# The projection of the memory moves from the end of the cached-page stage to its beginning

## The chip, the cores and the metric

The kernel runs on one core of one Trainium2 chip. The metric is the device time of one execution, in microseconds (us). Three runs of the kernel before gave 5818.49, 5828.3 and 5833.71 us; their median is 5828.3 us.

A core has five engines that run side by side, each through its own list of instructions, strictly in order: TensorE (PE in the profile; its weight loads are PEld), VectorE (DVE), ScalarE (ACT), GpSimd (POOL) and SyncE (SP, which here only issues transfers). ACT and POOL issue transfers too. An engine that waits for a semaphore holds up everything that stands behind the wait in its list.

## What is computed

One layer of a hybrid decoder, in fp32, for a prompt of 2048 tokens and for 8 sequences of 4 new tokens each with 8192 cached tokens. The parts that matter here:

```python
mk, mv = mem_project(mem_prompt, norm_mem_kv[l], mem_wk[l], mem_wv[l])
xp, ... = trunk_layer(xp, mk, mv, ...)                 # the prompt
xs, ... = trunk_layer(xs, cache_mem_k[l], ...)         # the 8 sequences, diff attention over cached pages

def mem_project(mem, g, wk, wv):                       # 256 memory tokens x 1024, weights 1024 x 512
    m = rmsnorm(mem, g)
    return ((m @ wk)..., (m @ wv)...)

def trunk_layer(x, mem_k, mem_v, ...):
    cols = rmsnorm(x) @ w_in
    o_a = gdn_mixer(...)        # gated delta rule, a recurrence over the tokens
    o_b = attn_fn(...)          # prompt: causal; sequences: over 64 cached pages of 128 tokens each
    o_c = rwkv7_mixer(...)      # RWKV-7, a recurrence over the tokens
    x = x + concat([o_a, o_b, o_c]) @ w_out
    x = x + mem_attend(rmsnorm(x), mem_k, mem_v, wq, wo)
    x = x + conv_ffn(...)
```

The projected memory, mk and mv, is an output, and the prompt's memory attention reads it in a later stage. It depends on inputs alone.

## The kernel before

`build` (from line 3924) opens one stage after the other. The stage of the cached pages (lines 4138 to 4182) is a block in which every engine runs two lists that are woven into one.

**The pages.** `paged_lanes` (line 1078) holds the attention of the 8 sequences. It has 162 slots. Slot 0 loads the first six groups of four pages of keys; slot 1 + 16b + k works on group k of sequence b. For b from 0 to 7 it turns a group of keys over on PE (8 transposes, line 1213), copies them out of PSUM on ACT (L1342) and DVE (L1401), and scores every fourth slot (L1223, 8 matmuls). For b from 1 to 8 it also does the softmax and the product with the values (L1254, L1274) of the sequence before. So slots 1 to 16 only turn and score, slots 17 to 128 do both, slots 129 to 144 only finish sequence 7, slots 145 to 160 are empty but for one small product, and slot 161 does the last norm (L1317). SP issues three of the four key pages of each group, ACT the fourth; the values come through POOL, ACT and SP.

**The other list.** It also has 162 slots, made of three parts that share three PSUM banks and one stretch of SBUF: `gdn_lanes` (D, line 2956; 3 tiles of 128 tokens, 24 slots each), `rwkv_lanes` (R, line 2534; 3 tiles, 25 slots each) and `memory_project_lanes` (W, line 1511; 15 slots). In D and R each tile is a chain: "pre" to "X0" or "RV" prepare the chunk; Y1 W1 ... Y5 W5 invert a triangular matrix in five levels (PE L2523, ACT, PE L2529 and L2530, DVE); KS SA OD, twice, carry the state over two chunks (L2692, L2699, L2708 to L2712 in R); "post" norms the output on DVE, and "back" turns it and SP stores it. W loads two tiles of the memory (L1532), norms them on ACT (L1549 to L1555), turns them on PE (L1567), and multiplies eight blocks of weights of 512 KB each (loads L1528, matmuls L1578 and L1582), which DVE copies out; SP stores the two results (L1540, L1541).

**What sets the order.** `weave` puts the slots of its lists in the order of their share of the whole. Both have 162, so slot n of the pages is followed by slot n of the other list, on every engine. `in_turn` joins the parts of the other list: before the first slot of the next part, each engine waits until the part before has stored its results. D is first (slots 0 to 71), then R (72 to 146), then W (147 to 161). A third list on SP, `states`, issues small loads for later stages. The stage after this one begins when every engine is through.

Of the kernel before, what the change touches and what calls it, by code (L numbers as in the profile page):

```python
# [41 lines left out]
LEAD = 3  # L42
# [194 lines left out]
def weave(*lanes):  # L237
    order = sorted(((i + 0.5) / n, j) for j, (_, n) in enumerate(lanes) for i in range(n))
    for _, j in order:
        next(lanes[j][0])  # L240
    for lane, _ in lanes:
        for _ in lane:
            raise ValueError("a lane has more slots than it says")
# [1267 lines left out]
def memory_project_lanes(nc, st, pr, C, gains):  # L1511
    L = Lanes()
# [7 lines left out]
    squared, logged, rooted, scaled, turned, placed, done, kept, stored = (  # L1520
        st.sem("w_" + s) for s in ("squared", "logged", "rooted", "scaled", "turned", "placed", "done", "kept", "stored"))
# [84 lines left out]
    def pool_lane(pool):  # L1606
        for _ in plan:
            yield

    L.sp, L.pe, L.act, L.dve, L.pool = sp_lane, pe_lane, act_lane, dve_lane, pool_lane  # L1610
    return L

# [20 lines left out]
def in_turn(eng, one, done, two):  # L1633
    yield from one
    for sem, n in done:
        eng.wait_ge(sem, n)
    yield from two
# [2286 lines left out]
def build(nc, ins, outs, upto=99):  # L3924
    pr = Prog(nc, ins, outs)
# [10 lines left out]
    with Stage(nc) as st:  # L3936
# [4 lines left out]
        g_mix, g_mem, g_ffn, g_kv = (st.sb(n, [P, KD]) for n in ("g_mix", "g_mem", "g_ffn", "g_kv"))  # L3941
# [17 lines left out]
        with Stage(nc) as ds:  # L3959
            ones_half, g_sub = ds.sb("ones_half", [P, P]), ds.sb("g_sub", [P, 1])  # L3960
            C = Consts()
# [17 lines left out]
            A_, C = C, Consts()  # L3979
# [14 lines left out]
            with Stage(nc) as fs:  # L3994
# [3 lines left out]
                with Stage(nc) as olds:  # L3998
# [15 lines left out]
                    with Stage(nc) as ls:  # L4014
# [5 lines left out]
                        with nc.Block() as block:  # L4020
                            @block.tensor
                            def _(pe):
                                for j, (src, dst) in enumerate(jobs):
                                    if j >= 4:
                                        pe.wait_ge(kept, j - 3)
                                    n, m = src.shape
                                    r = slice(0, n) if j < 9 else slice(32, 32 + n)
                                    pe.transpose(tp[j % 4][0:m, 0:n], src, pr.ident[r, r]).then_inc(turned, 1)
# [33 lines left out]
                with Stage(nc) as ws:  # L4062
                    D_ = prompt_lanes(nc, ws, pr, A_, qT, kT, v)
# [27 lines left out]
            with Stage(nc) as ms:  # L4091
# [8 lines left out]
                two = (slice(0, HD), slice(HD, P))  # L4100
                with Stage(nc) as es:
                    arrived, z = es.sem("arrived"), es.sem("z")
                    with nc.Block() as block:
# [7 lines left out]
                        def _(dve):  # L4111
# [21 lines left out]
                loads = [(t[:, :], ins[x][0:NS, 0:NS]) for t, x in  # L4133
                         ((quad, "c_quad"), (qstrict, "c_quad_strict"), (qincl, "c_quad_incl"))]
# [3 lines left out]
                with Stage(nc) as ps:  # L4138
                    K_ = paged_lanes(nc, ps, pr, A_)
                    banks = [ps.ps(f"shared{j}", [P, 512]) for j in range(3)]  # L4140
                    with Shared(ps, banks) as gs:
                        D_ = gdn_lanes(nc, gs, pr, S_g, C, 0, LEAD)
                    with Shared(ps, banks) as rs_:
                        R_ = rwkv_lanes(nc, rs_, pr, S_r, C, 0, LEAD)
                    with Shared(ps, banks) as ms_:
                        W_ = memory_project_lanes(nc, ms_, pr, C, g_kv)
                    loads_in, r_in = ps.sem("loads_in"), ps.sem("r_in")
                    done = ((D_.stored, 16 * LEAD), (r_in, 16 * len(r_loads)))
                    n_slots = D_.slots + R_.slots + W_.slots
                    last = ((R_.stored, 16 * LEAD),)  # L4150
                    turns = lambda eng, one, two, three: (
                        in_turn(eng, in_turn(eng, one(eng), done, two(eng)), last, three(eng)), n_slots)

                    def states(sp):
                        for dst, src in r_loads:
                            sp.dma_start(dst, src).then_inc(r_in, 16)
                        for dst, src in loads:
                            sp.dma_start(dst, src).then_inc(loads_in, 16)
                            yield
                        sp.wait_ge(loads_in, 16 * len(loads))  # L4160

                    with nc.Block() as block:
                        @block.sync
                        def _(sp):
                            weave((K_.sp(sp), K_.slots), turns(sp, D_.sp, R_.sp, W_.sp), (states(sp), len(loads)))

                        @block.tensor
                        def _(pe):
                            weave((K_.pe(pe), K_.slots), turns(pe, D_.pe, R_.pe, W_.pe))

                        @block.scalar
                        def _(act):
                            act.preload_act_table_set("natural_log_exp_and_others")
                            weave((K_.act(act), K_.slots), turns(act, D_.act, R_.act, W_.act))

                        @block.vector
                        def _(dve):
                            weave((K_.dve(dve), K_.slots), turns(dve, D_.dve, R_.dve, W_.dve))

                        @block.gpsimd  # L4180
                        def _(pool):
                            weave((K_.pool(pool), K_.slots), turns(pool, D_.pool, R_.pool, W_.pool))
                levels = ss.sb("levels", [P, 7, P])
                T_s = ss.sb("T_s", [P, NB, 3, HD])
                f_rows_old = ss.sb("f_rows_old", [NB * 2, D_FF])
# [4 lines left out]
                with Stage(nc) as wst:  # L4190
# [10 lines left out]
                    def state_out(sp):  # L4201
                        for b in range(NB):
                            for hh in range(2):
# [4 lines left out]
                                loads=[(levels[:, :, :], ins["c_levels"])])  # L4208
# [11 lines left out]
                                last=((state_kept, 16 * 2 * NB),))  # L4220
                ss.__exit__(None, None, None)
                pr.y_p, pr.y_s = outs[0][0], outs[1].rearrange("b q d -> (b q) d")
                with Stage(nc) as ls:
# [9 lines left out]
                    banks = [ls.ps(f"bank{j}", [P, 512]) for j in range(6)]  # L4233
                    with Shared(ls, banks) as first:
                        D_ = gdn_lanes(nc, first, pr, S_g, C, LEAD, TILES - LEAD)
                        R_ = rwkv_lanes(nc, first, pr, S_r, C, LEAD, TILES - LEAD)
# [113 lines left out]
```

## Time and profile before

| | us |
|---|---|
| Median of the three runs | 5828.3 |
| Profiled execution, first to last instruction | 5822.6 |
| Stage of the cached pages: page table load to the first transfer of the next stage | 1351.9 to 2085.4 |
| of it W alone, first load to last matmul | 2016.1 to 2073.8 |

Over the whole span PE is busy 90%, DVE 40%, ACT 26%, POOL 12%. These are averages over stages with different limits; the stage in question is 734 us of the 5823 and has to be read by itself. In the profile a line such as L1401 is a line of the kernel; a time in a timeline is counted from the span's first instruction; PEclk is the share of TensorE's full clock (2.4 GHz) that was granted, where 0.5 is its lower level (1.2 GHz).

### The profile page before, as it was taken

Reading aid. Unit: us, or ns where it says so; the run is one execution under the profiler, and the core shown is the slowest. Engines: PE = TensorE matmul, PEld = TensorE weight load, DVE = VectorE, ACT = ScalarE, POOL = GpSimd, SP = SyncE. Lnnn points to the kernel's source line nnn. Section 1 sums busy time; section 2 is a strip of 40 time slices with the busy share of each in tenths; the row PEclk is TensorE's granted clock in tenths of the full one; section 3 lists DMA queues with packets and bytes.
Section 4 is the critical chain, followed back from the end, with each engine's and each line's share of the span. In section 5 each row is a group of like instructions: output and inputs, shape, how many; then the busy total and the mean of one; then the engine's idle time right before and its main releaser. Section 6 shows DMA issues by size and latency. Waiting matters only on the chain. (4 is left out here: it accounts for less than half of the span.)

```text
span 5822.6 us, 91930 instructions
## 1 busy us (share of the span) xinstructions
PE 5259.4 (90%) x35274; PEld 3280.5 (56%) x35274; DVE 2325.3 (40%) x5433; ACT 1496.9 (26%) x3423; POOL 715.4 (12%) x935
## 2 busy tenths in 40 slices
PE   8989999996778667899989999989999899989998
PEld 5644445554556555666656555565555655656554
DVE  1156655543445423453434343353433534221222
ACT  3235443331222201221222221222212222112111
POOL 0012221111322201110101101011001100010000
PEclk9989999997889867799998999999999899997998
DMA  3110111104878523022231222312223122241332
GB/s 99 48 31 32 33 34 34 35 31 148 245 229 252 145 40 95 27 86 73 82 89 43 80 76 83 101 42 80 81 78 111 40 73 75 74 133 51 89 89 64
DMA packets 747337, 487.66 MB, mean 84 GB/s; under 512 B 78191, under 2 KB 728431, under 8 KB 746868
## 3 DMA queue, kind: packets, MB, share of 16 engines
q1 hardware_dynamic: 674134, 384.95, 23.2%
q10 hardware_dynamic: 60480, 63.27, 3.4%
q0 software_dynamic: 12288, 33.57, 1.9%
q8 instruction: 281, 4.60, 0.3%
q14 instruction: 154, 1.26, 0.1%
HBM read 432.57 MB, written 49.09 MB: 83 GB/s over the span
## 5 line engine op out<-in xcount | busy, mean ns | idle before, releaser
L3493 PE MATMUL s_f_b<-s_f_h,s_f_W 128*128 128x416 f32 (+2 forms) x4480 | 1645.3, 523 | 26.2 <-DMA s_f_h<-o_t 16.9
L3493 PEld LDWEIGHTS s_f_b<-s_f_h,s_f_W 128*128 128x128 f32 x4480 | 847.7, 193 | 708.1 <-issue 589.4
L3551 PE MATMUL s_f_b<-s_f_a,s_f_W 128*128 128x416 f32 (+2 forms) x1760 | 640.1, 520 | 0.1
L539 PE MATMUL s_p_acc<-s_hT,s_p_W 128*128 128x416 f32 x1600 | 625.6, 538 | 6.9 <-DMA s_p_W<-in_w_in_dram 6.9
L3551 PEld LDWEIGHTS s_f_b<-s_f_a,s_f_W 128*128 128x128 f32 x1760 | 331.1, 191 | 266.6 <-issue 221.8
L539 PEld LDWEIGHTS s_p_acc<-s_hT,s_p_W 128*128 128x128 f32 x1600 | 299.7, 196 | 285.0 <-issue 268.3
L3751 DVE TENSOR_TENSOR s_f_xT<-s_f_xT,s_f_b 128x416 f32<-128x416 f32 (+2 forms) x160 | 93.6, 586 | 598.2 <-PE s_f_b L3551 533.1
L928 ACT ACTIVATE s_prob<-s_s_ps,s_ntop 128x512 f32<-128x512 f32 (+3 forms) x320 | 196.4, 619 | 367.9 <-DVE s_ntop L979 367.8
L3772 POOL TENSOR_TENSOR s_f_ex<-s_f_ex,s_f_mix 128x416 f32<-128x416 f32 (+2 forms) x105 | 112.1, 1068 | 1357.8 <-ACT s_f_mix L3580 1357.4
L3623 ACT ACTIVATE s_f_raw<-s_f_b 128x416 f32<-128x416 f32 (+2 forms) x110 | 56.9, 517 | 770.4 <-PE s_f_b L3493 770.4
L976 DVE TENSOR_REDUCE s_ntop<-s_s_ps 128x2 f32<-128x1024 f32 (+3 forms) x160 | 169.8, 1061 | 62.0 <-PE s_s_ps L876 59.8
L1213 PE MATMUL s_tp<-s_ident,s_K 128*128 128x128 f32 x1024 | 156.6, 300 | 32.6 <-DMA s_K<-in_cache_diff_k_dram 20.6
L3684 DVE TENSOR_SCALAR s_f_mix<-s_f_raw,s_f_taps,s_f_bias 128x416 f32<-128x416 f32 (+1 forms) x110 | 57.4, 522 | 314.7 <-ACT s_f_raw_s L3626 169.5
L3633 ACT ACTIVATE s_f_val<-s_f_b 128x416 f32<-128x416 f32 (+2 forms) x110 | 56.8, 516 | 457.4 <-PE s_f_b L3493 453.3
L1187 POOL DMA_DIRECT2D s_V<-in_cache_diff_v_dram x256 | 138.8, 542 | 276.1 <-issue 273.2
L876 PE MATMUL s_s_ps<-s_kT,s_qT 32*128 32x512 f32 (+3 forms) x640 | 163.0, 586 | 0.0
L1213 PEld LDWEIGHTS s_tp<-s_ident,s_K 128*128 128x128 f32 x1024 | 124.5, 153 | 52.3 <-issue 40.0
L1056 POOL TENSOR_SCALAR s_prob<-s_prob,s_alpha 128x512 f32<-128x512 f32 (+3 forms) x160 | 103.2, 660 | 277.1 <-DVE s_alpha L1006 274.3
L3542 PE MATMUL s_f_b<-s_f_a,s_f_W 128*128 128x416 f32 (+2 forms) x320 | 127.2, 552 | 0.9 <-DVE s_f_a L3742 0.9
L3580 ACT ACTIVATE s_f_mix<-s_f_xT 128x416 f32<-128x416 f32 (+2 forms) x105 | 57.6, 551 | 271.9 <-DVE s_f_xT L3751 270.8
L3236 DVE TENSOR_TENSOR s_g_sq<-s_g_sq,s_bank 128x384 f32<-128x384 f32 x52 | 28.8, 554 | 246.0 <-PE s_bank L2530 246.0
L1401 DVE COPY s_kT<-s_tp 128x512 f32<-128x512 f32 x128 | 88.1, 688 | 89.2 <-PE s_tp L1213 88.2
(787 smaller groups left out, 7912.2 us busy)
## 6 DMA issues: line engine op xcount, KB each, us to landing
s_f_W<-in_ffn_w_in_dram SPq DMA_DIRECT2D x220, 512.0 KB, 3.8
s_K<-in_cache_diff_k_dram SPq DMA_DIRECT2D x384, 128.0 KB, 3.3
s_f_W<-in_ffn_w_out_dram SPq DMA_DIRECT2D x80, 448.0 KB, 3.8
s_V<-in_cache_diff_v_dram POOLq DMA_DIRECT2D x256, 128.0 KB, 3.8
s_V<-in_cache_diff_v_dram ACTq DMA_DIRECT2D x192, 128.0 KB, 3.6
cols_t<-s_p_out ACTq DMA_DIRECT2D x100, 208.0 KB, 1.9
s_f_W<-in_w_out_dram SPq DMA_DIRECT2D x40, 512.0 KB, 4.6
s_f_W<-in_ffn_w_out_dram SPq DMA_DIRECT2D x40, 512.0 KB, 4.1
```

The source lines that it names most:

```text
L539: mm = pe.matmul(self.acc[n % 2][:, 0:CH], self.W[:, u, k, :], self.hT[:, k, c * CH:(c + 1) * CH], start=(k == 0), stop=(k == KD - 1))
L876: mm = pe.matmul(s_ps[hh][:, m, 0:wd], qT[r:r + 32, b, i * P:(i + 1) * P], kT[r:r + 32, b, 512 * c:512 * c + wd], start=True, stop=True)
L928: e = act.activation(prob[:, slot(n, c), r, 0:wd], s_ps[hh][:, m, 0:wd], ACT.Exp, scale=scale, bias=ntop[:, u, c, r:r + 1], accum_out=den[ ...
L976: dve.tensor_reduce(ntop[:, u, c, 2 * hh:2 * hh + 2], s_ps[hh][:, :, 0:wd], AX.X, ALU.max)\
L1056: m = pool.tensor_scalar(prob[:, k, 2 * hh + 1, 0:wd], prob[:, k, 2 * hh + 1, 0:wd], alpha[:, n % 2, c, 2 * hh + 1:2 * hh + 2], 1.0, ALU.m ...
L1187: pool.dma_start(V_[:, g % VG, i, :], vp[page_of(pool, g, i)].rearrange("a p h d -> p (a h d)"))\
L1213: mm = pe.transpose(dst[:, i, :], K[:, g % KG, i, h * P:(h + 1) * P], pr.ident[:, :])
L3493: mm = pe.matmul(bank(u)[:, 0:G], w[:, k, :], h[:, k, 0:G], start=(k == 0), stop=(k == KD - 1 and kind != "op"))
L3542: mm = pe.matmul(bank(u)[:, 0:G], w[:, k, :], qT[:, k, 0:G], start=(k == 0), stop=(k == MH - 1))
L3551: mm = pe.matmul(bank(u)[:, 0:G], w[:, k, :], a[:, f % NA, 0:G], start=(k == 0), stop=(k == len(part) - 1))
L3751: dve.tensor_tensor(xT[:, m, 0:G], xT[:, m, 0:G], bank(u)[:, 0:G], ALU.add).then_inc(E.sem[kind + "k"], 1)
L3772: pool.tensor_tensor(acc[:, 0:GROUPS[c]], acc[:, 0:GROUPS[c]], sq[:, m % 2, 0:GROUPS[c]], ALU.add).then_inc(E.sem["add"], 1)
```

## The change

W becomes the first part of the other list, D the second and R the third. W now has slots 0 to 14, D 15 to 86, R 87 to 161. The waits between the parts follow: D's first slot waits for W's stores (`projected`), R's first slot for D's stores and for R's constants as before. Nothing is added or dropped in the work itself. `memory_project_lanes` hands out its semaphore `stored`, and the memory of the three parts is opened in the new order, at the same place.

```diff
@@ memory_project_lanes
+    L.stored = stored
     L.sp, L.pe, L.act, L.dve, L.pool = sp_lane, pe_lane, act_lane, dve_lane, pool_lane
@@ build
                     banks = [ps.ps(f"shared{j}", [P, 512]) for j in range(3)]
+                    with Shared(ps, banks) as ms_:
+                        W_ = memory_project_lanes(nc, ms_, pr, C, g_kv)
                     with Shared(ps, banks) as gs:
                         D_ = gdn_lanes(nc, gs, pr, S_g, C, 0, LEAD)
                     with Shared(ps, banks) as rs_:
                         R_ = rwkv_lanes(nc, rs_, pr, S_r, C, 0, LEAD)
-                    with Shared(ps, banks) as ms_:
-                        W_ = memory_project_lanes(nc, ms_, pr, C, g_kv)
                     loads_in, r_in = ps.sem("loads_in"), ps.sem("r_in")
+                    projected = ((W_.stored, 32),)
                     done = ((D_.stored, 16 * LEAD), (r_in, 16 * len(r_loads)))
-                    n_slots = D_.slots + R_.slots + W_.slots
-                    last = ((R_.stored, 16 * LEAD),)
+                    n_slots = W_.slots + D_.slots + R_.slots
                     turns = lambda eng, one, two, three: (
-                        in_turn(eng, in_turn(eng, one(eng), done, two(eng)), last, three(eng)), n_slots)
+                        in_turn(eng, in_turn(eng, one(eng), projected, two(eng)), done, three(eng)), n_slots)
...
-                            weave((K_.sp(sp), K_.slots), turns(sp, D_.sp, R_.sp, W_.sp), (states(sp), len(loads)))
+                            weave((K_.sp(sp), K_.slots), turns(sp, W_.sp, D_.sp, R_.sp), (states(sp), len(loads)))
...
-                            weave((K_.pe(pe), K_.slots), turns(pe, D_.pe, R_.pe, W_.pe))
+                            weave((K_.pe(pe), K_.slots), turns(pe, W_.pe, D_.pe, R_.pe))
```

ACT, DVE and POOL change in the same way. A line number after the edit is one higher than before.

PE at the beginning of the stage, before: groups of keys (s_K) stand between the steps of D's first tile (s_g_...).

```order
L1213 MATMUL s_tp<-s_ident,s_K 128x128 x8
L3025 MATMUL s_shared<-s_g_sq,s_ones_half 128x384 x2
L3030 MATMUL s_shared<-s_g_g,s_incl 64x6 x2
L3033 MATMUL s_shared<-s_g_g,s_ones 64x6 x2
L3035 MATMUL s_shared<-s_g_g,s_chunk 128x6 x2
L3039 MATMUL s_shared<-s_ident,s_g_cq 128x128 x3
L1213 MATMUL s_tp<-s_ident,s_K 128x128 x16
```

PE at the same place now, slots 5 to 7: the last transposes of the memory (s_w_x), then the first block of weights (s_w_W, with the turned memory s_w_mT).

```order
L1567 MATMUL s_shared<-s_ident,s_w_x 128x128 x4
L1213 MATMUL s_tp<-s_ident,s_K 128x128 x8
L1223 MATMUL s_s_ps<-s_kT,s_qd 32x512 x8
L1578 MATMUL s_shared<-s_w_W,s_w_mT 128x128 x16
L1582 MATMUL s_shared<-s_w_mT,s_w_W 128x256 x8
L1213 MATMUL s_tp<-s_ident,s_K 128x128 x8
```

The blocks of weights stand between the first 16 groups of keys, one to a group.

PE where W ends and D begins now, slots 13 to 16: the last block, the groups 13 to 15 of sequence 0, and D's first step (L3026, with its inputs s_g_sq).

```order
L1578 MATMUL s_shared<-s_w_W,s_w_mT 128x128 x16
L1213 MATMUL s_tp<-s_ident,s_K 128x128 x8
L1223 MATMUL s_s_ps<-s_kT,s_qd 32x512 x8
L1213 MATMUL s_tp<-s_ident,s_K 128x128 x16
L3026 MATMUL s_shared<-s_g_sq,s_ones_half 128x384 x2
```

D's first step, which followed the first group of keys, follows the sixteenth.

PE near the end of the stage, before: R's third tile goes from its last level into the first of its two state steps, with products of the last sequence's values (s_V) between.

```order
L2523 MATMUL s_shared<-s_r_rs,s_r_ep 64x64 x12
L2530 MATMUL s_shared<-s_r_Dx,s_r_kp 64x64 x12
L2692 MATMUL s_shared<-s_S_r,s_r_KR 64x64 x12
L1274 MATMUL s_o_ps<-s_V,s_PT 32x256 x16
L2699 MATMUL s_shared<-s_r_rhs,s_r_Dx 64x64 x6
L2708 MATMUL s_shared<-s_r_Bt,s_r_APb 64x64 x6
```

The same piece of R's third tile now.

```order
L2524 MATMUL s_shared<-s_r_rs,s_r_ep 64x64 x12
L2531 MATMUL s_shared<-s_r_Dx,s_r_kp 64x64 x12
L2693 MATMUL s_shared<-s_S_r,s_r_KR 64x64 x12
L2700 MATMUL s_shared<-s_r_rhs,s_r_Dx 64x64 x6
L2709 MATMUL s_shared<-s_r_Bt,s_r_APb 64x64 x6
```

Of the pages nothing stands there any more: they have run out, and R's last 17 slots are alone on the engines, where W's 15 were.

## Rows read from the trace of the kernel before

**Rows 1.** The page's first line: the span.
```profile
span 5822.6 us, 91930 instructions
```

**Rows 2.** Engines by stretch: from:to, length, busy us of each, PEclk, DMA share, GB/s.
```profile
1380.80:1434.60 53.80, 45.10 (x638) 34.65 (x638) 24.73 (x47) 15.74 (x30) 18.33 (x26) 0.87 0.75 224
1434.60:1952.00 517.40, 416.56 (x5011) 294.13 (x5011) 255.79 (x546) 143.39 (x271) 151.13 (x250) 0.89 0.76 230
1952.00:2005.90 53.90, 40.73 (x652) 30.75 (x646) 16.38 (x40) 8.34 (x16) 18.58 (x32) 0.84 0.51 148
...
2029.10:2073.60 44.50, 44.39 (x320) 42.77 (x321) 4.43 (x12) 0.00 (x0) 0.00 (x0) 0.95 0.21 62
...
1985.50:1999.00 13.50, 11.26 (x101) 8.36 (x96) 2.71 (x8) 0.48 (x1) 1.61 (x3) 0.50 0.26 80
```

**Rows 3.** Line L1401 by stretch: DVE busy us (copies of turned keys), PEclk, DMA share.
```profile
1478.20:1546.60 68.40, 10.31 (x15) 0.90 0.83 254
...
1881.30:1952.00 70.70, 10.29 (x15) 0.93 0.64 185
```

**Rows 4.** Timeline, beginning of the stage: start, us, engine, instruction, [idle before <-what ended it].
```profile
1354.22 19.48 SPq L1150 DMA_DIRECT2D s_K<-in_cache_diff_k_dram  x18
...
1373.74 0.43 SPq L2999 DMA_DIRECT2D s_g_cq<-cols_t  x1
...
1380.82 0.69 DVE L1401 COPY s_kT<-s_tp 128x512 f32<-128x512 f32 x1
...
1386.58 0.69 DVE L1401 COPY s_kT<-s_tp 128x512 f32<-128x512 f32 x1 [0.35 <-PE s_tp L1213]
...
1389.70 1.09 PE L1213 MATMUL s_tp<-s_ident,s_K 128*128 128x128 f32 x8
```

**Rows 5.** Timeline, end of the stage: W, its last store, the next stage's first transfer.
```profile
2016.11 0.34 SPq L1532 DMA_DIRECT2D s_w_x<-in_mem_prompt_dram  x1
...
2020.64 1.06 ACT L1549 ACTIVATE s_w_kr<-s_w_x 128x1024 f32<-128x1024 f32 x1 [6.71 <-DMA s_w_x<-in_mem_prompt_dram]
...
2023.68 1.94 PE L1567 MATMUL s_shared<-s_ident,s_w_x 128*128 128x128 f32 x8 [10.27 <-ACT s_w_x L1555]
...
2075.84 0.47 SPq L1541 DMA_DIRECT2D out_dram<-s_mV  x1
...
2085.42 0.35 SPq L685 DMA_DIRECT2D s_levels<-in_c_levels_dram  x1
```

**Rows 6.** Tile views of s_w_W, then s_mV: time from issue to landing.
```profile
DMA to landing us min/median/max: 3.8/4.0/9.1
...
DMA to landing us min/median/max: 3.8/3.8/3.8
```

**Rows 7.** Timeline, R's third tile: a score, levels, state steps, start of "post".
```profile
1954.03 1.92 PE L1223 MATMUL s_s_ps<-s_kT,s_qd 128*32 128x512 f32 x16
...
1972.41 0.92 PE L2523 MATMUL s_shared<-s_r_rs,s_r_G 64*64 64x64 f32 x24 [0.31 <-DVE s_r_Dx L2795]
...
1976.36 0.55 DVE L2795 TENSOR_TENSOR s_r_Dx<-s_r_Dx,s_shared 128x384 f32<-128x384 f32 x1
...
1977.81 0.92 PE L2523 MATMUL s_shared<-s_r_rs,s_r_ep 64*64 64x64 f32 x24
...
1980.88 0.92 PE L2692 MATMUL s_shared<-s_S_r,s_r_KR 64*64 64x64 f32 x24 [0.66 <-DVE s_r_Dx L2795]
...
1981.85 0.61 DVE L2888 TENSOR_TENSOR s_r_rhs<-s_r_rhs,s_shared 64x192 f32<-64x192 f32 x2 [1.02 <-PE s_shared L2692]
...
1987.07 1.54 PE L2699 MATMUL s_shared<-s_r_rhs,s_r_Dx 64*64 64x64 f32 x12
...
1995.24 1.55 PE L2692 MATMUL s_shared<-s_S_r,s_r_KR 64*64 64x64 f32 x24 [1.67 <-DVE s_S_r L2795]
...
2000.15 0.91 PE L2699 MATMUL s_shared<-s_r_rhs,s_r_Dx 64*64 64x64 f32 x12
...
2005.92 0.54 DVE L2908 TENSOR_REDUCE s_r_om<-s_r_o 128x6 f32<-128x384 f32 x1
```

More of the change, by code:

```diff
@@ L4173, in _ @@
                             act.preload_act_table_set("natural_log_exp_and_others")
-                            weave((K_.act(act), K_.slots), turns(act, D_.act, R_.act, W_.act))
+                            weave((K_.act(act), K_.slots), turns(act, W_.act, D_.act, R_.act))
                         @block.vector
                         def _(dve):
-                            weave((K_.dve(dve), K_.slots), turns(dve, D_.dve, R_.dve, W_.dve))
+                            weave((K_.dve(dve), K_.slots), turns(dve, W_.dve, D_.dve, R_.dve))
                         @block.gpsimd
                         def _(pool):
-                            weave((K_.pool(pool), K_.slots), turns(pool, D_.pool, R_.pool, W_.pool))
+                            weave((K_.pool(pool), K_.slots), turns(pool, W_.pool, D_.pool, R_.pool))
                 levels = ss.sb("levels", [P, 7, P])
```

## The prediction

> **What bounds the kernel now.** The page gives the span, 5822.6 us [rows 1], 5.7 us less than the median of the runs, 5828.3; I add the sum to the median. I read the busy time by stretch first, because the edit touches one stage of 734 us. From slot 17 of the pages to slot 128 PE is busy 416.6 of 517.4 us, 81%, and no other engine comes near; in the first 16 slots it is 45.1 of 53.8 [rows 2]. That is an engine with short waits, so there work that is added to PE shows nearly in full. The reader is to see then how the two ends of the stage differ. W, alone, keeps PE busy 44.4 of 44.5 us at a clock of 0.95 [rows 2]: nothing lies beside it, but PE loses nothing either. The timeline of the end gives what surrounds it: the first load of W is issued at 2016.11, when R's store has landed, and the last store at 2075.84 [rows 5]. Last I read the timeline of R's third tile for what a recurrence costs by itself [rows 7].
>
> **The change part by part.** I count in the stage's own slots; each term is a difference of the time at which the next stage can start.
>
> 1. The end loses W: from 2016.11 to the landing of its last store, 2075.84 + 3.8 [rows 5, 6] = 2079.6. That is -63.5 us.
>
> 2. The beginning gains W. SP's 18 key pages end at 1373.7 [rows 4], and W's first load takes the place of D's. From the issue to ACT's first instruction it took 2020.64 - 2016.11 = 4.5, and from there to the transposes 3.0 [rows 5]: 1381.3, with one key copy on ACT (I take DVE's 0.69, rows 4) 1382. Slots 2 to 5 each turn one group of keys (1.94 for eight transposes at the lower clock, rows 5) and half as many transposes of the memory: 2.9 each, 11.6 in all, 1393.6; the second memory tile's 3.0 on ACT lies beside them. Slots 6 to 13 hold W's 44.4 [rows 2], eight groups of keys at 1.09 [rows 4] and two scores at 1.92 [rows 7]: 57.0, so 1450.6. Slot 14 turns and scores once more (3.0), DVE makes two copies (1.4), SP issues two stores (0.9), they land (3.8): 1459.7. Now every engine stands at the wait for W's stores, and behind it stand the key copies of the slots that follow, so PE runs dry too. D's load, its wait and the copy after it took 1380.82 - 1373.74 = 7.1, and the next slot 5.8 [rows 4]. Slot 17 starts at 1472.6 instead of 1434.6 [rows 2]: +38.0. Bounds: slots 2 to 5 at the higher clock (1.09 and 0.55) save 5.0, and a D load as quick as W's 4.5 saves 2.6, so +30.4; two blocks of weights that land in 9.1 instead of 3.8 [rows 6] add 10.6, so +48.6. W's eight weight loads are issued between key pages on SP, two slots ahead: two slots are 2 x 57.0/8 = 14 us, more than 9.1, which is why I cost them at nothing.
>
> 3. Slots 17 to 128 do the same page work beside a recurrence that stands 15 slots earlier. D's slots 2 to 16 come in, R's 114 to 128 go out. The first kind, seen in D's second tile, took 68.4 for 15 key groups; the second took 70.7; the mean of all 112 groups gives 15 x 517.4/112 = 69.3 [rows 2, 3]. So -2.3, and about twice that spread, 5, to either side.
>
> 4. Slots 129 to 144, the last sequence's softmax and values, lie beside R's slots 114 to 129 instead of 129 to 144, which took 53.9 [rows 2]. The R slots that come took 70.7 with 16 full key groups [rows 3]; without the groups' PE time (16 x 1.09 + 4 x 1.92 = 25.1) they would take 46.6 if PE were all that counts. So between -7 and +17; I take 0, the row with the same page work.
>
> 5. R's slots 130 to 146, 17 of them, are alone. Before, only the last two were, from 2005.9 to 2016.1, 10.2 us. A level took 1976.36 + 0.55 - 1972.41 = 4.5, the last one 3.1, a state step 1980.88 to 1982.46 and 2000.15 to 2005.92, together 7.35 [rows 7]. With a level without its first matmuls and copy (3.0): 3.0 + 3 x 4.5 + 3.1 + 2 x 7.35 + 10.2 = 44.5 at the higher clock. At the lower clock the same matmuls take 1.55 instead of 0.92 and a state step's second piece 8.2 instead of 5.8 [rows 7]: a level's 2.6 us on PE become 4.4, a whole step 10.4, and the sum is 4.2 + 3 x 6.3 + 4.2 + 2 x 10.4 + 10.8 = 58.9. In the stretch before, which held these same slots, the mean clock was 0.84 [rows 2], 32% at the lower level: 44.5 + 0.32 x 14.4 = 49.1. The pages' last norm now stands ahead of R's last transposes on PE and ACT: 1. So 50.1 - 10.2 = +39.9, between +35.3 and +49.7.
>
> Sum: -63.5 + 38.0 - 2.3 + 0 + 39.9 = +12.1, and 5828.3 + 12 = 5840 us. PE's dense 44 us leave a place where nothing was beside them for one where PE was busy 84% already, and what takes their old place leaves PE idle in between.
>
> On the clock: after a wait of PE the 13.5 us from 1985.5 were granted the lower level throughout, with PE busy 11.3 of them [rows 2]. The Trainium skill ("TensorE: Matmul & The Clock Gate", section "HAM oscillation — how this bites in real kernels") says that matmuls in bursts between waits lose the higher clock again and again. By that the recurrence alone would run at 1.2 GHz, and term 5 would be its upper bound; the mixture of the row gives 49.1. This rule speaks against the change and makes the first rival.
>
> **The rivals.**
>
> The tail at the lower clock (slower). Place: R alone, slots 145 to 161, and the light slots 129 to 144 before it. For it: PE is busy about 2.6 of 4.5 us in a level, less than in the stretch that fell to the lower level [rows 2, 7]; against it: in the row of the same slots 68% had the higher one, though with page work in the gaps. It decides if the mean clock of slots 145 to 161 is below 0.6. Term 5 gets +9.8 and term 4, with the same preparation work at that level, about +3: +25, so 5853 us.
>
> Page work that comes off one for one (faster side). D and R took from 1380.82 to 2016.11, 635.3, with all the pages' slots beside them [rows 4, 5]. If leaving the first 16 groups behind takes their 25.1 us of PE off this path in full, R ends at 1466.8 + 610.2, and with the 1 of term 5 the difference is -2; with the quicker beginning (-7.6) and a tail at the higher clock (-4.6) it is -14: 5814 us. For it: PE is the bound of the middle [rows 2]. Against: a recurrence without pages waits on its own chain [rows 7], so PE time that is freed there becomes waiting.
>
> Weights that come late. In the beginning the transfers' share is 0.75 at 224 GB/s already, while W's stretch had 0.21 [rows 2]; if the blocks land not 14 but 17 us after their issue, five of them cost 3 each: +27, so 5855 us. Against: the longest landing seen is 9.1 [rows 6]. The Trainium skill ("DMA: Bandwidth & Descriptors", section "Issuing engines are not separate DMA queues") says that transfers issued by SP, ACT and POOL share the same 16 engines, so that W's loads do queue with the pages'; no row here has both at once.
>
> **How the numbers follow.** The forecast, 5840 with its own range 5822 to 5852, has 0.55; the tail at the lower clock 0.27; page work off one for one 0.12; late weights 0.06. About 0.3%, 17.5 us, is what a measurement can tell from no change. The forecast lies within it but for its upper end (0.07 of its 0.55); the rival of the clock lies mostly beyond (0.22 of 0.27), late weights nearly all (0.05): slower 0.34. Of the faster side's 0.12 half goes past -17.5, and I add as much for a middle that gains more than 5: faster 0.10. Same: 0.56. For the range I add the term bounds that come with the likelier cases: 5812 to 5866.
>
> **What would show it.** Right: the first block of weights starts near 1394 to 1398; slot 17's key copy near 1473; between W's last matmul and D's first PE waits about 13 us; slots 17 to 128 take 510 to 520; after the last product with the values R alone takes 45 to 59, with PE busy about half, and the next stage's first transfer stands near 2097. Wrong: a beginning that costs under 30 us (W hidden in PE's waits), a middle that changes by over 10 either way, a tail under 44, or gaps at L1578 put down to s_w_W.

## The result, and the profile after

The changed kernel takes 5850.6 us, the median of six runs (5837.3 to 5852.2), against 5823.9 for the kernel before, run beside it (5818.5 to 5833.7): a ratio of 1.0035 with the 95% interval 1.0025 to 1.0045, so it is slower, by some 20 us by the ratio and 26.7 by the medians. A second set of ten runs gave 5848.4 and 1.0040 (1.0028 to 1.0053). The profiled execution spans 5849.4 us against 5822.6 [rows 1].

Where the time went is read by stretch, as for [rows 2]. The columns are the same: from:to, length, busy us (instructions) of PE, PEld, DVE, ACT and POOL, then PE's granted clock, the DMA share and GB/s.

```profile
1378.90:1393.90 15.00, 10.09 (x72) 7.56 (x72) 5.94 (x9) 7.22 (x13) 0.00 (x0) 0.83 0.70 186
1393.90:1445.00 51.10, 51.10 (x400) 47.43 (x397) 9.95 (x21) 4.18 (x7) 0.00 (x0) 1.00 0.70 207
1445.00:1467.70 22.70, 12.74 (x69) 8.40 (x67) 5.23 (x15) 6.47 (x14) 1.82 (x2) 0.66 0.50 157
1467.70:1983.30 515.60, 416.09 (x5197) 294.16 (x5199) 243.16 (x502) 136.90 (x256) 161.01 (x264) 0.88 0.76 231
1983.30:2053.80 70.50, 46.69 (x470) 30.47 (x465) 31.81 (x80) 16.18 (x31) 15.27 (x26) 0.66 0.38 104
2053.80:2063.20 9.40, 5.80 (x165) 5.31 (x167) 2.04 (x4) 0.98 (x2) 2.52 (x3) 1.00 0.01 2
2063.20:2114.30 51.10, 25.50 (x280) 22.64 (x276) 14.05 (x34) 3.53 (x9) 0.00 (x0) 0.50 0.02 5
```

Three things are to be seen. W's blocks keep PE busy without a gap, as they did alone in [rows 2]; then come 22.7 us in which PE is busy for 12.7 only, at a clock of 0.66. The long middle has its old length. The last three rows are where the loss lies: slots 129 to 144 took 70.5 us where the row of before has 53.9, and R alone, with its last store, goes on for 60.5 us (9.4 + 51.1), 51.1 of them at half the clock.

The hole in the beginning, in the timeline (it answers to [rows 4]):

```profile
1393.90 3.84 PE L1578 MATMUL s_shared<-s_w_W,s_w_mT 128*128 128x128 f32 x32
...
1449.46 0.47 SPq L1541 DMA_DIRECT2D out_dram<-s_mV  x1
1454.01 1.97 PE L1213 MATMUL s_tp<-s_ident,s_K 128*128 128x128 f32 x8 [5.09 <-DMA out_dram<-s_mV]
1455.04 0.39 SPq L3000 DMA_DIRECT2D s_g_cq<-cols_t  x1
1460.80 2.93 PE L3026 MATMUL s_shared<-s_g_sq,s_ones_half 128*128 128x384 f32 x4 [4.81 <-ACT s_g_sq L3121]
1467.68 0.69 DVE L1401 COPY s_kT<-s_tp 128x512 f32<-128x512 f32 x1 [0.35 <-PE s_tp L1213]
```

PE waits 5.1 us for W's last store, and another 4.8 for D's load, which SP could issue only after that store.

The end of the stage (it answers to [rows 5, 7]; L2524 is the first matmul of a level, L2530 its second):

```profile
2009.95 0.90 PE L2718 MATMUL s_shared<-s_ident,s_r_o 128*128 128x128 f32 x3 [7.10 <-DVE s_r_o L2796]
...
2037.15 1.00 POOL L2515 TENSOR_TENSOR s_r_G<-s_r_APb,s_levels 128x384 f32<-128x384 f32 x1 [15.18 <-DVE s_r_APb L2867]
...
2041.01 0.58 POOL L1187 DMA_DIRECT2D s_V<-in_cache_diff_v_dram  x1 [0.42 <-issue]
...
2044.77 3.64 PE L1274 MATMUL s_o_ps<-s_V,s_PT 128*32 128x256 f32 x32 [6.59 <-DMA s_V<-in_cache_diff_v_dram]
...
2053.83 0.34 PE L2530 MATMUL s_shared<-s_r_kp,s_r_Dx 64*64 64x64 f32 x4 [0.25 <-ACT s_r_kp L2729]
...
2056.70 0.92 PE L2524 MATMUL s_shared<-s_r_rs,s_r_G 64*64 64x64 f32 x24 [1.20 <-DVE s_r_Dx L2796]
...
2066.12 1.54 PE L2524 MATMUL s_shared<-s_r_rs,s_r_G 64*64 64x64 f32 x24 [1.20 <-DVE s_r_Dx L2796]
...
2106.36 0.47 SPq L2597 DMA_DIRECT2D o_t<-s_r_oT  x1
2114.33 0.35 SPq L685 DMA_DIRECT2D s_levels<-in_c_levels_dram  x1
```

PE waits 7.1 us for a chain of DVE steps of R, and 6.6 for the last values. Those were issued late: POOL waited 15.2 us for R's scores from DVE, which it masks (L2515), and the last value pages stand behind that step in its list. From 2063.2 on the same matmuls take 1.54 us instead of 0.92.

All kernels of this study can be laid side by side by five points of the stage. Times are us after the issue of the page table's load, from the timelines: the copy of slot 17's keys, the copy of the last keys, the first step of slot 145 (or what follows R's last state step, where that is slot 145), the last store of the other list's last recurrence, and the next stage's first transfer. The middle below is the stretch from slot 17 to the last keys.

| kernel | slot 17 | last keys | slot 145 | last store | next stage | median of runs |
|---|---|---|---|---|---|---|
| before | 82.8 | 598.2 | 654.0 | 662.1 | 733.5 | 5823.9 |
| before, second profile | 83.5 | 602.1 | 658.4 | 666.4 | 737.6 | 5824.1 (one run) |
| after | 117.6 | 631.3 | 703.7 | 756.3 | 764.2 | 5850.6 |
| after, second profile | 118.2 | 629.7 | 701.2 | 755.6 | 763.6 | 5848.4 |
| no last values | 117.6 | 630.9 | 697.4 | 749.9 | 757.4 | 5849.6 |
| no last sequence | 118.0 | 627.2 | 686.9 | 738.6 | 746.0 | 5836.7 |
| PE filled | 118.7 | 624.7 | 697.7 | 742.9 | 750.9 | 5842.0 |
| D's load early | 106.4 | 616.4 | 687.9 | 742.2 | 750.2 | 5832.3 |
| no W, order of after | 98.4 | 605.9 | 678.5 | 727.1 | 733.8 | 5837.4 |
| no W, order of before | 82.5 | 608.3 | 665.1 | 673.2 | 686.1 | 5776.8 |
| W, R, D | 117.3 | 643.3 | 703.2 | 748.2 | 756.2 | 5846.0 |
| W beside R's end | 82.5 | 603.5 | 692.9 | 701.0 | 712.6 | 5802.2 |
| three mends | 108.0 | 619.6 | 695.4 | 740.7 | 748.6 | 5830.4 |
| three mends, values sooner | 106.6 | 618.8 | 682.8 | 728.1 | 736.1 | 5828.0 |

From one execution to the next the middle alone varies by 3 us (515.4 and 518.6 in before, 513.7 and 511.5 in after), and what these fourteen executions spent outside the stage runs from 5073 to 5092 us. So a difference of 3 us between two rows says nothing, and the stage of one profiled execution can stray further from what the medians say. From the two profiles of each, the stage is 30.7 and 26.0 us longer and the rest of the kernel 3.9 and 2.5 shorter: the loss lies in the stage.

### The profile page after: what moved, and what is told of

The parts are those of the page before. It is cut to its first block and busy times, and to the rows that moved or that the text cites. A ratio compares the mean times of both kernels' runs of the same rounds, so it can differ in the third digit from the quotient of the medians.

```text
span 5849.4 us, 91929 instructions
## 1 busy us (share of the span) xinstructions
PE 5268.8 (90%) x35274; PEld 3287.8 (56%) x35274; DVE 2327.4 (40%) x5433; ACT 1499.6 (26%) x3423; POOL 717.5 (12%) x935
## 5 line engine op out<-in xcount | busy, mean ns | idle before, releaser
L976 DVE TENSOR_REDUCE s_ntop<-s_s_ps 128x2 f32<-128x1024 f32 (+3 forms) x160 | 169.9, 1062 | 62.0 <-PE s_s_ps L876 59.7
L1401 DVE COPY s_kT<-s_tp 128x512 f32<-128x512 f32 x128 | 88.3, 690 | 163.7 <-PE s_tp L1213 163.2
L1342 ACT ACTIVATE s_kT<-s_tp 128x512 f32<-128x512 f32 x128 | 75.9, 593 | 223.8 <-PE s_tp L1213 219.9
```

What stands on the lines that cost most here:

```text
L976: dve.tensor_reduce(ntop[:, u, c, 2 * hh:2 * hh + 2], s_ps[hh][:, :, 0:wd], AX.X, ALU.max)\
```

## The experiments

**The end of the stage: late values, R's chain, or the clock?** First the values of the last sequence were not loaded at all.

```diff
-    for g in range(G):
+    for g in range(G - 16):
         at = max(at + 1, applied((g - VG) // 4) + 1 if g >= VG else 0)
...
+                if g >= G - 16:
+                    continue
```

> The kernel after, but the values of the last sequence (16 groups of four pages) are not loaded: its products use the values that lie in the buffers, so the work on PE is the same. Three theories for slots 129 to 144, which took 70.5 us and were forecast at 53.9. Late values: the last value pages are issued on POOL and ACT behind R's steps, PE waits 6.6 us for them, and what follows is late by that; then the stretch falls to 62 or less and the run to 5838 to 5843. R's own chain: these R slots (114 to 129) took 70.7 before beside full page work and 70.5 after beside light work, so pages don't set it; then the stretch stays at 67 or more and the run at 5847 or more. Lower clock: the stretch stays too, and its mean clock stays near 0.66.

The timeline of that kernel at its last product with the values, and at slot 145:

```profile
2039.83 3.64 PE L1276 MATMUL s_o_ps<-s_V,s_PT 128*32 128x256 f32 x32
...
2048.85 0.34 PE L2532 MATMUL s_shared<-s_r_kp,s_r_Dx 64*64 64x64 f32 x4 [0.25 <-ACT s_r_kp L2731]
```

The wait is gone, and from the last keys to slot 145 it is 66.5 us instead of 72.4 and 71.6. The stage is 6.5 shorter than in the mean of the two profiles of after; the runs, 5849.6, don't show it and lie where the second theory had them (5847 or more). So the late values are about 6 of the 16 us by the profile; the expected 62 was missed, and most of the excess stays.

Then the last sequence's softmax, turned probabilities and products were left out too, so that R stands alone there (the same in PE's, ACT's and DVE's lists).

```diff
...
-                if 1 <= b <= NB:
+                if 1 <= b < NB:
                     if k == 1:
                         top_of(b - 1)
...
```

> The kernel after without the softmax, the turned probabilities and the products with the values of the last sequence: in slots 129 to 144 R stands alone. R's own chain: R's slots 114 to 129 alone take 60 us or more where they took 70.5 with that page work, the run is 5836 to 5850. Late values or page work on PE: they fall to 55 or less (70.7 less the key groups' 25.1 on PE is 46), the run is 5835 or less. Lower clock: the stretch is granted the lower level nearly throughout and stays at 65 or more.

Its timeline:

```profile
2007.15 0.90 PE L2721 MATMUL s_shared<-s_ident,s_r_o 128*128 128x128 f32 x3 [8.24 <-DVE s_r_o L2799]
...
2022.35 1.44 PE L2629 MATMUL s_shared<-s_ones_half,s_r_ksq 128*128 128x2 f32 x6 [6.06 <-DVE s_r_ksq L2799]
...
2029.73 0.99 POOL L2518 TENSOR_TENSOR s_r_G<-s_r_APb,s_levels 128x384 f32<-128x384 f32 x1 [60.89 <-DVE s_r_APb L2870]
...
2039.56 0.49 PE L2533 MATMUL s_shared<-s_r_kp,s_r_Dx 64*64 64x64 f32 x4 [0.58 <-ACT s_r_kp L2732]
```

With nothing beside them, R's slots 114 to 129 (as before counts them; 129 to 144 here) take 59.7 us from the last keys to slot 145, just under the 60 expected for R's own chain and well above the 55. In before the same distance, with R's levels and state steps and all of the last sequence's work, was 55.8 and 56.2. These slots end one tile and prepare the next: PE waits 8.2 us for a row of DVE steps of half a us each, one after the other, and 6.1 for a row of ACT and DVE steps.

The same 16 slots of R, from the first state step of its second tile to the second step of its third tile's first level, in before, in after and in this kernel (columns as above):

```profile
1883.00:1955.90 72.90, 56.40 (x644) 39.60 (x640) 42.74 (x98) 23.85 (x45) 14.81 (x25) 0.93 0.63 186
...
1982.90:2053.80 70.90, 47.06 (x474) 30.84 (x474) 31.98 (x81) 16.18 (x31) 15.28 (x26) 0.66 0.39 105
...
1981.40:2039.60 58.20, 32.79 (x316) 25.48 (x316) 26.26 (x68) 12.06 (x25) 3.48 (x4) 0.58 0.05 13
```

Without the groups of keys the slots are 2.0 us shorter (in the second profiles 75.3 and 70.0, so 5.3), though the keys' work on PE is 25.1. PE's busy time fell by 9.3 only, at a clock of 0.66 where it had 0.93, and its idle time rose from 16.5 to 23.8. Alone, at 0.58, they take 58.2: the lower clock is there, but not the 65 of the third theory.

The third theory, the clock, was tried by filling PE: eight turns of the identity in each of 29 page slots (`16 * b + k` from 131 to 159).

```diff
+                if 16 * b + k >= 131:
+                    pe.wait_ge(copied, 4 * NB)
+                    for i in range(8):
+                        pe.transpose(s_ps[:, P * (i % 4):P * (i % 4) + P], pr.ident[:, :], pr.ident[:, :])
```

> The kernel after, with eight turns of the identity (1.09 us at the higher clock, 1.94 at the lower) added on PE to each page slot from 131 on, into the bank of the scores, which is free by then. Lower clock: with PE filled, R's last tile is granted the higher level, a level takes 4.4 to 5 us instead of 6.2, and the run comes down by 5 to 15, to 5835 to 5846. R's own chain on PE, ACT and DVE: the added turns stand in front of R's matmuls in PE's order, 31 of them cost up to 34 us, and the run goes up by 10 to 30.

Busy time and clock from slot 129 to the product's end, then to the last store:

```profile
1978.60:2043.20 64.60, 47.21 (x455) 34.22 (x451) 31.14 (x78) 14.31 (x27) 14.81 (x25) 0.82 0.41 113
2043.20:2095.40 52.20, 42.23 (x686) 37.11 (x685) 16.67 (x40) 6.46 (x15) 3.01 (x3) 0.92 0.01 2
```

The clock rose from 0.64 to 0.82 and from 0.62 to 0.92 (the same stretches of after). The first stretch did not get shorter: 72.9 from the last keys to slot 145, against 72.4 and 71.6. The second did: from slot 145 to the last store 45.3 instead of 52.5 and 54.4. So the filling is worth 7 to 9 us in the tail and nothing in slots 129 to 144; the run came down by 6 to 9 as well. What the higher clock alone would be worth in these slots the run does not show, since the turns also stand in front of R's steps in PE's list.

**The order of the recurrences.** If R's preparation is what costs, D in its place should cost less.

```diff
-turns(pe, W_.pe, D_.pe, R_.pe)
+turns(pe, W_.pe, R_.pe, D_.pe)
...
```

> The kernel after with the two recurrences in the order R, D: D's last tile stands in slots 145 to 161 and D's slots 114 to 129 beside the last sequence's values. R's own chain: if what was slow is R's long preparation on ACT and DVE and its products on POOL, the end becomes shorter by 8 to 20 us with D's (D's key groups took 68.4 where R's took 70.7, so little by that row), the run 5832 to 5845. If any recurrence alone at the end is bound by its own waits at the lower clock, the run is 5845 to 5855.

D in slots 129 to 144 took 59.9 from the last keys to slot 145 and its tail 45.0 to the last store: together 104.9 us against 125.0 and 125.9. The end is 20 to 21 us shorter, as the first forecast had it (8 to 20) or a little more. But from slot 17 to the last keys it is now 526.0, 12 to 15 more, and the stage is shorter by 7.7 only. The run, 5846.0, is 2 to 5 us below after, by the ratio (1.0037) level with it, and lies in the second forecast. So R's slots at the end were dearer than D's by some 20 us, and most of that came back in the middle.

**The hole between W and D.** W's tensors were moved so that D's first tile has SBUF of its own during W; SP issues its load in W's fourth slot, D waits for W's last copy instead of the stores, and R waits for the stores.

```diff
-                    projected = ((W_.stored, 32),)
-                    done = ((D_.stored, 16 * LEAD), (r_in, 16 * len(r_loads)))
+                    projected = ((W_.kept, 8),)
+                    done = ((W_.stored, 32), (D_.stored, 16 * LEAD), (r_in, 16 * len(r_loads)))
...
+                                if n == 3:
+                                    two.load(eng)
```

> The kernel after, with W's tensors moved so that none lies where D's first load goes: D's first load is issued in W's fourth slot, D waits for W's eighth block to be copied out, not for W's stores, and R waits for the stores. PE's gap between W's last matmul and D's first, 15.8 us, falls to 3 to 6. If the gap costs its length, slot 17 comes 10 to 12 earlier and the run falls to 5838 to 5842. If the middle takes it back (the same page work is then left for a PE that is busy 81%), the run falls by 0 to 4 only.

The timeline of PE at the hand-over:

```profile
1449.83 1.09 PE L1213 MATMUL s_tp<-s_ident,s_K 128*128 128x128 f32 x8
1451.26 1.10 PE L1213 MATMUL s_tp<-s_ident,s_K 128*128 128x128 f32 x8 [0.34 <-ACT s_kT L1342]
1452.54 1.56 PE L3028 MATMUL s_shared<-s_g_sq,s_ones_half 128*128 128x384 f32 x4 [0.18 <-ACT s_g_sq L3123]
```

The two waits of 5.1 and 4.8 us are 0.3 and 0.2 now, slot 17 comes 11.5 us earlier, and the gain is kept to the end of the stage: 13.7. The runs fell by 16 to 18, more than the 10 to 12 expected. The middle did not take it back.

**W left out, at either place.** Fifteen empty slots stand for W, first in the order of after.

```diff
-                        W_ = memory_project_lanes(nc, ms_, pr, C, g_kv)
+                        W_ = idle_lanes(15, C)
...
-                    projected = ((W_.stored, 32),)
+                    projected = ()
```

> The kernel after without W: 15 empty slots stand in its place at the head (the projection of the memory is left out, and its results are set to zero by POOL), D and R stand where they stood. With the next kernel this divides the change in two: what W costs at either place, and what moving D and R by 15 slots costs. Forecast by the terms: W at the head costs the 34.8 us by which slot 17 came later, so this run is 5814 to 5820; slots 129 to 144 and R alone stay at 70 and 60, since W is not there. Rival: the higher clock and the banks that W leaves behind have a part in the slow end, and then these stretches change by over 5 either way.

Then the same edit in the order of before.

> The kernel before without W: 15 empty slots in its place at the end (the projection of the memory is left out). W at the end costs 63.5 by the timeline, so this run is 5758 to 5764, and the difference to the kernel after without W, the cost of moving D and R by 15 slots, is 53 to 60 us. Rival: without W's dense work at the end the next stage starts at the lower clock, and less than 63.5 comes off (50 to 58).

At the end W costs 49 us by the runs (ratio 0.9917, 0.9896 to 0.9938) and 47 to 52 by the stage, less than the 63.5 forecast and than the 50 to 58 of the rival. The rival's reason is not it: the first 100 us of the next stage were granted 0.50 throughout, with W ahead of them (before) as without. From R's store to the next stage it is 12.9 us instead of 71.5, 58.6 less; the pages' last norm is what stands at the end now. The rest is this execution's middle, 525.8, which is 7 to 10 longer than in before. At the head W costs 30 us by the stage of the profiled execution, but that is the quickest of its ten; by the medians it is 11 to 13. The forecast of 35, and with it the run's 5814 to 5820, was wrong: 5837.4. The waits of PE from 1365 to 1450 in that kernel say why:

```profile
PE s_tp L1213 <- DMA s_K<-in_cache_diff_k_dram: 28.1, 11, 10.1
PE s_shared L3042 <- ACT s_g_sq L3137: 17.2, 1, 17.2
```

Without W, PE waits 28.1 us for keys and 17.2 for D's first load. W's blocks lay on these waits: slot 17 comes 19.2 us earlier without W, and is still 15.6 later than in before. W is cheaper at the head than at the end, by 20 us in the stages and 36 to 38 by the medians. What the change costs is the shift of D and R by 15 slots: 47.7 us by the two stages, 61 by the medians (forecast 53 to 60). The stretches at the end are nearly as slow without W as with it: 72.6 from the last keys to slot 145 and 48.7 from there to the last store, against 72.4 and 71.6, and 52.5 and 54.4.

**W where PE is idle.** In before, W waited for R's last store because it shares R's banks and SBUF. Here its tensors lie in the key buffers, free after slot 129, its banks are the pages' own, and its slots stand beside R's last levels and state steps.

```diff
...
-    B = [st.ps(f"w_b{j}", [P, 512]) for j in range(3)]
+    x = K_.K[:, 0:2, :, :].rearrange("p a b c -> p a (b c)")
...
+    W = K_.kT[:, 0:3, :, :].rearrange("p j a b -> p j (a b)").rearrange("p j (k n) -> p j k n", n=P)
+    B = [K_.s_ps] + [t[:, :, :].rearrange("p i n -> p (i n)") for t in K_.tp]
...
+                    w_at = [(i + 0.6) / K_.slots for i in (129, 130, 133, 134, 135, 136, *range(137, 146))]
```

> The kernel before, with W beside the end of R: W's tensors lie in the buffers of the keys and their turned copies, which are free after slot 129, its banks are the pages' (the scores' bank after slot 129, the two of the turned keys after slot 136), its loads are issued in slots 129 to 136 and its blocks stand in slots 137 to 145 beside R's last levels and state steps. PE was busy 40.7 of 53.9 us there and W adds 44.4: if PE's idle time takes W in, slots 129 to 146 and W's stores end at 2046 to 2055 instead of 2079.6, and the run falls to 5795 to 5805. If W's blocks of 4 to 8 us each delay R's matmuls behind them in PE's order, so that every step of R waits for a block, it is 5810 to 5825.

The stretches from the last keys to the end of the last product, and to R's store; then PE's order there, with W's blocks (L1591) between R's steps (L2705, L2712):

```profile
1956.00:2032.60 76.60, 71.10 (x884) 59.74 (x879) 21.88 (x49) 13.31 (x25) 18.56 (x32) 0.96 0.59 176
2032.60:2052.20 19.60, 12.00 (x111) 11.23 (x108) 8.56 (x21) 1.94 (x6) 0.00 (x0) 0.83 0.05 17
```

```profile
2001.21 0.91 PE L2705 MATMUL s_shared<-s_S_r,s_r_KR 64*64 64x64 f32 x24
2002.05 1.16 PE L1591 MATMUL s_s_ps<-s_kT,s_K 128*128 128x128 f32 x8
...
2009.28 1.93 PE L1274 MATMUL s_o_ps<-s_V,s_PT 128*32 128x256 f32 x32
2011.14 0.91 PE L2712 MATMUL s_shared<-s_r_rhs,s_r_Dx 64*64 64x64 f32 x12
```

R's steps do wait for blocks, but PE is busy 71.1 of 76.6 us at a clock of 0.96. The last store of W and R is issued 701.0 us into the stage, where W's last was at 724.0 and 728.0 in the two profiles of before. The run is 5802.2, ratio 0.9963 (0.9952 to 0.9973): 23 us faster than before and 46 to 48 faster than after.

**Second profiles, and three mends.** Both kernels were profiled again, unchanged.

> The kernel before, unchanged, for a second look at its stretches. Slots 17 to 128 took 515.4 us in its first profile, but 525.8 and 521.0 in the two kernels that have the same work there (without W at the end, W beside R), and 506 to 514 in the five in which D and R stand 15 slots later. If the first profile was a quick one, this one has 518 to 528 and the move gains about 10 us there, not the 2.3 forecast; if it is typical, 512 to 518.

> The kernel after, unchanged, timed beside the others and looked at a second time. Slots 129 to 144 should take 68 to 72 again and R alone 58 to 62, slots 17 to 128 506 to 516; the run 5843 to 5852.

The middle of before was 518.6, at the border of the two forecasts, and after's stretches came out as expected, but for R alone, 62.3 us to the next stage where 58 to 62 was forecast. Over all kernels with D and R 15 slots later the middle took 506.1 to 513.7 (nine executions), over the four in the old order, two of before and two of other kernels, 515.4 to 525.8: the move gains there, more likely 5 to 10 us than 2.

Then three mends at once: D's load early, PE filled, and the last sequence's value pages issued by SP alone.

```diff
...
+            if s in v_slot and v_slot[s] >= G - 16:
+                all_values(sp, v_slot[s])        # the four transfers of a group, on SP
...
```

> The kernel after with three parts at once: D's first load early (alone: 18 us less), eight turns of the identity in each page slot from 131 on (alone: 9 less), and the last sequence's value pages issued by SP only, which stands behind no step of R there. If the parts add up, the last values are no longer waited for (6.6 us), slots 129 to 144 take 60 to 65 and the run is 5818 to 5824, the time of the kernel before; if they share a gain, 5826 to 5834. Neither reaches W beside R's end (5802), if what the order costs is R's own chain at the end.

SP's issues and PE's last product, in the timeline:

```profile
2007.49 21.77 SPq L1149 DMA_DIRECT2D s_V<-in_cache_diff_v_dram  x20
...
2036.73 3.64 PE L1286 MATMUL s_o_ps<-s_V,s_PT 128*32 128x256 f32 x32 [8.54 <-DMA s_V<-in_cache_diff_v_dram]
```

The values came no sooner: SP needs 21.8 us for 20 of them, 1.09 each, and PE waits 8.5 us. The wait for POOL had become a wait for SP's issue. The run, 5830.4, lies where parts that share a gain were expected (5826 to 5834). So the values went back to three engines, and the last two groups were issued one and two slots earlier instead.

```diff
...
+    v_slot[139] += v_slot.pop(140) + v_slot.pop(141)
...
```

> The kernel after with D's first load early and the eight turns of the identity, as in the run before, but with the values left on POOL, ACT and SP: the last two value groups are issued one and two slots earlier, with the group before them, so that on POOL and ACT they stand ahead of R's masks and exponentials. If the issue behind R's steps makes the values late, PE's wait of 6.6 us before the last product falls to 2 or less, slots 129 to 144 lose 4 to 7 us and the run is 5817 to 5825. If the wait is only passed on to R's next step, the stretch stays at 67 or more and the run at 5828 to 5834.

The last product of that kernel:

```profile
2024.23 1.93 PE L1275 MATMUL s_o_ps<-s_V,s_PT 128*32 128x256 f32 x32
```

No wait is left before the last product. From the last keys to slot 145 it is 64.1 us, 8.9 less than with PE filled alone and 2.4 less than with no last values and no filling (66.5), and the stage is 736.1, that of before (733.5 and 737.6). The run, 5828.0, is 3 us above the expected range and level with before (0.9998, 0.9988 to 1.0008).

## Why the prediction was right and wrong

The forecast was 5840 with 5812 to 5866; the time lies in the range, but 10.6 us above the forecast. The change itself was missed by more, 26.7 us by the medians for 12.1; that the time came nearer is luck, for the median that the sum was put on, 5828.3, was 4.4 above the one of six runs. The difference, 20 us by the ratio, is past the 17.5 us that were to count as the same time, so the outcome that had the best chance (same, 0.56) did not come. Its five terms, against what the two pairs of profiles measured (difference of the points of the table):

| term | forecast | first profiles | second profiles |
|---|---|---|---|
| 1, W leaves the end (last store to next stage) | -63.5 | -63.5 | -63.2 |
| 2, W enters the beginning (to slot 17) | +38.0 | +34.7 | +34.7 |
| 3, slots 17 to 128 | -2.3 | -1.7 | -7.2 |
| 4, slots 129 to 144 | 0 | +16.6 | +15.3 |
| 5, R's last slots alone | +39.9 | +44.5 | +46.3 |
| sum | +12.1 | +30.7 | +26.0 |

**Right.** The mechanism of terms 1 and 2: the blocks start at 1393.9 in a stage that began 1.8 us earlier than in before, the forecast being 1394 to 1398; weights are never waited for (they landed in 5.1 us in the median, 6.3 at most), so the third rival falls, and PE's waits at the hand-over are 9.9 us where 13 were forecast. Only the premise that work added to PE there shows nearly in full does not hold: of the 34.7 us W is 19.2, the rest is waiting for keys and for D's first load that shows without W too. The middle stays within its 5 us in one pair and at its edge in the other. Page work does not come off one for one either: with 16 groups of keys fewer beside them, 25.1 us of PE, R's slots 114 to 129 are 2 to 5 us shorter.

**Wrong: term 4.** The step was "between -7 and +17; I take 0, the row with the same page work". It should have been the other row: R's same 16 slots took 72.9 and 75.3 us beside the full page work of before, 70.9 and 70.0 in after beside the last sequence's softmax and values only, and 58.2 alone. (The 70.7 of [rows 3] spans 15 groups of keys, not 16, and less 25.1 it is 45.6, not 46.6; the step fails with either.) The chain of R's steps over PE, DVE and ACT sets these slots, and work that is taken from PE beside them turned mostly into waiting of PE and into time at the lower clock. From the last keys to slot 145, R alone takes 59.7, already some 4 more than slots 129 to 144 took in before; the last sequence's softmax, turns and products, which stand between R's steps in each engine's list, add 6.8, and the late values 5 to 6 (8.9 where they were issued sooner with PE filled). The values were late behind R's masks on POOL: its last two were issued at 2041.0 and 2042.2, ACT's last three from 2034.5 to 2037.4. That is a wait that the change made by putting another part of R beside the last values; I had counted PE's work there and not what stands ahead of the transfers' issue on another engine.

**Half right: the first rival.** Its condition held, the mean clock of slots 145 to 161 was 0.58 (9.4 us at 1.00, 51.1 at 0.50), and its 5853 us is nearer to the result than the forecast. But it reached that with +9.8 in term 5 and +3 in term 4, where +4.6 to +6.4 and +15 to +17 were measured, so that it came so near is luck. Of the second, 12 to 13 go with the late values and the last sequence's steps; what the clock has in that and in R's own chain is not shown. R alone, PE busy in bursts for half of the time, ran 51.1 us on end at the lower level, and with its waits filled at 0.92. That agrees with what the prediction took from the Trainium skill ("TensorE: Matmul & The Clock Gate", section "HAM oscillation — how this bites in real kernels"), that short bursts of matmuls between waits lose the higher clock; there the waits were for DMA, here for DVE and ACT.

What is not settled is the size of the middle's gain, why W costs 11 to 13 us at the head by the medians where its profiled execution says 30, and what the clock alone costs in slots 129 to 144. An estimate for the last: of PE's 32.8 us in R's 58.2 alone, at a clock of 0.58, some 27 ran at the lower level; at the higher they would take some 16 (0.92 for 1.54), so some 11 us, less what other waits hide.

## What to carry to other kernels

When two lists of work are woven and one is shifted against the other, ask of each stretch which of the two sets its length, and take the row that has that list's same steps; a chain of short dependent steps keeps most of its length when PE's work beside it goes (2 to 5 us of 25 came off here). Look there not only at the busy engine's work but at what is queued on the engines that issue its transfers. Dense work that needs no partner, like W here, did best where such a chain left PE idle (23 us faster than before), and the memory and banks for it may be those that the other list has just given up.

## What the runs showed of the hardware

A transfer of a value page whose address comes from the page table cost SP 1.09 us of issue each (20 in 21.8 us), a block of W's weights 0.39 to 0.44 (1.51 once). With all four transfers of each of the last 16 groups on SP, PE waited 8.5 us for them where three engines' issues had made it wait 6.6.

Eight turns of the identity in each of 29 slots, 1.04 to 1.97 us of PE each time, made the tail 7 to 9 us shorter although PE got more to do: the granted clock there was 0.92 against 0.62, and a level's first matmuls took 0.92 us in place of 1.54.
